# Where three conditioning vectors of the second layer are computed

**Profile.** The page is one execution under the profiler, slowest core; times in us unless marked ns, Lnnn a source line. Parts: engine busy times, 40 slices in busy tenths (PEclk is TensorE's granted clock), DMA queues, the critical chain, the costliest instruction groups (busy, mean ns, idle before and its releaser), DMA issues.

```text
span 1265.6 us, 17322 instructions
## 1 busy us (share of the span) xinstructions
PE 1152.1 (91%) x6180; PEld 731.0 (58%) x6180; DVE 554.5 (44%) x1348; ACT 322.6 (25%) x773; POOL 161.1 (13%) x195
## 2 busy tenths in 40 slices
PE   4899988999749999999987999998975999999997
PEld 2456746565546555555546888776563555555554
DVE  2069566421242445444552033486134244544444
ACT  3211233432222222222132011375022222122212
POOL 4100022000121111101101041300012111111100
PEclk9699997989869999999998999999976999999999
DMA  9869822583237999999955323200205999999992
GB/s 254 301 233 337 296 100 113 202 302 115 67 151 309 405 374 367 368 378 371 363 187 178 100 100 117 84 2 2 99 34 200 374 389 366 372 368 378 354 351 84
DMA packets 76711, 301.95 MB, mean 239 GB/s; under 512 B 5540, under 2 KB 34448, under 8 KB 52080
## 3 DMA queue, kind: packets, MB, share of 16 engines
q1 hardware_dynamic: 73392, 291.03, 61.7%
q0 software_dynamic: 2832, 8.61, 2.2%
q10 hardware_dynamic: 432, 1.57, 0.3%
HBM read 291.87 MB, written 9.32 MB: 238 GB/s over the span
## 4 chain that ended last, share of the span: by engine, by line
PE 83%; DMA 4%; DVE 4%; ACT 2%; POOL 2%; issue 2%; SPq 1%; POOLq 0%; ACTq 0%; DVEq 0%; PEldq 0%
PE banks L573 31%; PE banks L815 17%; PE banks L853 14%; PE banks L837 9%; PE banks L582 4%; PE banks L611 3%; DMA a<-in_ada_w_dram 2%; PE banks L826 2%; PE banks L620 2%; DMA a<-sorted_rows 1%; PE banks L628 1%; POOL sorted_rows L1768 1%; ACT hT L982 1%; DVE a L1237 1%; DMA sorted_rows<-a,idx_sorted 1%
## 5 line engine op out<-in xcount | busy, mean ns | idle before, releaser
L815 PE MATMUL banks<-ring,a 128*64 128x256 f32 x1984 | 224.9, 379 | 3.5 <-POOL a L1780 3.5
L815 PEld LDWEIGHTS banks<-ring,a 128*64 128x64 f32 x1984 | 144.8, 137 | 99.3 <-issue 39.1
L1300 DVE SCALAR_TENSOR_TENSOR xT<-banks,mod,xT 128x128 f32<-128x128 f32 (+1 forms) x512 | 172.4, 410 | 39.8 <-PE banks L853 38.9
L853 PE MATMUL banks<-a 128*128 128x384 f32 x512 | 182.3, 499 | 3.0 <-ACT a L1030 2.6
L573 PE MATMUL banks<-ring,hT 128*128 128x256 f32 (+1 forms) x720 | 155.2, 378 | 5.8 <-ACT hT L982 5.8
L573 PEld LDWEIGHTS banks<-ring,hT 128*128 128x128 f32 x720 | 135.4, 192 | 27.3 <-issue 8.6
L1237 DVE TENSOR_TENSOR a<-a,banks 64x256 f32<-64x256 f32 x64 | 27.1, 423 | 258.8 <-ACT a L1015 258.8
L573 PE MATMUL banks<-hT,ring 128*128 128x384 f32 x384 | 129.2, 499 | 1.4 <-ACT hT L982 1.4
L853 PEld LDWEIGHTS banks<-a 128*128 128x128 f32 x512 | 91.8, 189 | 61.1 <-ACT a L1030 4.3
L837 PE MATMUL banks<-ring,a 128*64 128x512 f32 x512 | 124.0, 605 | 1.7 <-issue 1.2
L1780 POOL COPY a<-a 128x512 f32 x62 | 62.0, 999 | 455.1 <-PE banks L815 417.3
(11 more groups left out here) (196 smaller groups left out, 1086.7 us busy)
## 6 DMA issues: line engine op xcount, KB each, us to landing
ring<-in_moe_w_gate_dram SPq DMA_DIRECT2D x64, 1024.0 KB, 6.3
ring<-in_moe_w_up_dram SPq DMA_DIRECT2D x64, 1024.0 KB, 8.6
ring<-in_moe_w_down_dram SPq DMA_DIRECT2D x64, 1024.0 KB, 6.9
ring<-in_ada_w_dram SPq DMA_DIRECT2D x44, 1024.0 KB, 7.9
ring<-in_od_w_qkv_dram SPq DMA_DIRECT2D x12, 1024.0 KB, 5.1
ring<-in_ev_w_in_dram SPq DMA_DIRECT2D x6, 1024.0 KB, 12.4
a<-sorted_rows SPq DMA_DIRECT2D x12, 512.0 KB, 6.6
a<-in_ada_w_dram SPq DMA_DIRECT2D x4, 1024.0 KB, 29.6
```

The source lines that it names most:

```text
L815: mm = pe.matmul(bank[1][ROWS * k:ROWS * k + ROWS, 0:FF], teT[n % BUFFERS][:, c, :], w[k][:, c, :], start=(c == 0), stop=(c == KD - 1), ti ...
L853: mm = pe.matmul(bank[4 + 2 * (r % 2) + i][:, 0:TOK], y_pair[q % BUFFERS][:, P * (2 * r + i):P * (2 * r + i + 1)], weights_at[q % BUFFERS] ...
L1300: ins = ve.scalar_tensor_tensor(out=xT[:, c, a:b], in0=bank[pair + k][:, a:b], scalar=mcol(l, 5, c, j), in1=xT[:, c, a:b], op0=ALU.mult, o ...
```

**Starting point.**

| | before |
|---|---|
| time, median of 3 runs | 1265.83 us (1257.63 to 1271.24) |
| span of the profiled execution, the only time it has | 1265.6 us |
| TensorE matmul busy | 1152.1 us (91%) |
| VectorE, ScalarE, GpSimd busy | 554.5, 322.6, 161.1 us |
| layer-0 attention, 203 to 286 us: TensorE busy | 78.05 of 83 us |
| router to codes, 352 to 378 us: TensorE busy | 9.98 of 26 us |
| moved by DMA | 301.95 MB, mean 239 GB/s |

**Task.**

```python
for l in range(DEPTH):
    mod = (jax.nn.silu(cond) @ P['ada_w'][l] + P['ada_b'][l])[:, None, :]
    sh1, sc1, g1, sh2, sc2, g2 = jnp.split(mod, 6, axis=-1)
    h = rms_norm(x, P['norm1_g'][l]) * (1 + sc1) + sh1
    ...
    x = x + g1 * out
    h = rms_norm(x, P['norm2_g'][l]) * (1 + sc2) + sh2
    x = x + g2 * hier_moe(h, P, l)
```

**Patch.** Vectors 3, 4 and 5 of layer 1 leave the attention steps; vectors 1 and 2 are now at steps 7 and 15. In layer 0 the sums of vector 3 stand before the router and its columns after the transposes of the tokens; the sums of vector 4 after the ranking and its columns after the codes; sums and columns of vector 5 after those. Their twelve weight pieces stand behind the output projection's and before the experts'. Layer 1 is as it was.

```diff
--- before.py
+++ after.py
@@ -104,7 +104,7 @@
 
 IN_BLOCKS = [("glu_a", (0, 1)), ("glu_g", (0, 1)), ("glu_a", (2, 3)), ("glu_g", (2, 3)), ("rest", 0), ("rest", 1), ("rest", 2)]
 ADA_AFTER_BLOCK = {1: (0, 2), 2: (0, 3), 3: (0, 4), 4: (0, 5), 5: (1, 0)}
-ADA_AT_STEP = {2 + 5 * i: (1, 1 + i) for i in range(5)}
+ADA_AT_STEP = {7: (1, 1), 15: (1, 2)}
 ADA_LAG = 3
 
 CONV_AT_STEP = {"mean": 8, "centre": 8, "squares": 9, "var": 11, "std": 11, "normed": 12}
@@ -199,13 +199,23 @@
         for c in range(KD):
             g.add(("out", l, c), "v")
         g.add(("sumsq", l, 1), "s")
+        if l == 0:
+            g.add(("ada", 1, 3), "s")
         g.add(("router", l), "v")
         for t in range(NT):
             for b in range(2):
                 g.add(("htok", l, t, b), "s")
+        if l == 0:
+            g.add(("adaT", 1, 3), "v")
         g.add(("rank", l), "v")
+        if l == 0:
+            g.add(("ada", 1, 4), "s")
         for i in range(NT):
             g.add(("codes", l, i), "s")
+        if l == 0:
+            g.add(("adaT", 1, 4), "v")
+            g.add(("ada", 1, 5), "s")
+            g.add(("adaT", 1, 5), "v")
         for i in range(PAIRS // P):
             for b in range(2):
                 g.add(("sorted", l, i, b), "vs"[b])
@@ -244,6 +254,9 @@
                 out.append((("w_qkv", b), ("qkv", b, 2)))
         for b in range(4):
             out.append((("w_o", l, b), ("out", l, 2 * b + 1)))
+        if l == 0:
+            for s in (3, 4, 5):
+                ada(1, s)
         out.append(("experts", l))
     return out
 
@@ -755,6 +768,8 @@
                                 mixed if b == 0 and c == 0 else None)
 
             def routing(l):
+                if l == 0:
+                    ada_sums(1, 3)
                 out = opened(("router", l))
                 pe.wait_ge(sem("router_loaded"), 64)
                 for t in range(NT):
@@ -765,6 +780,8 @@
                     for b in range(2):
                         turn(opened(("htok", l, t, b)), [hT[:, 4 * b + j, tile(t)] for j in range(4)])
 
+                if l == 0:
+                    ada_columns(1, 3)
                 out = opened(("rank", l))
                 pe.wait_ge(sem("chosen"), l + 1)
                 m = rt[:, M_BOTH, :].rearrange("p (t e) -> p t e", t=NT)
@@ -772,9 +789,15 @@
                     product(out[:, NE * t:NE * t + NE], [(ones[:, :], m[:, s, :]) for s in range(t)] + [(below[:, :], m[:, t, :])])
                 product(out[:, NE * NT:NE * NT + NE], [(ones[:, :], m[:, s, :]) for s in range(NT)], True)
 
+                if l == 0:
+                    ada_sums(1, 4)
                 pe.wait_ge(sem("diagonals_ready"), l + 1)
                 for i in range(NT):
                     product(opened(("codes", l, i)), [(ones[:, :], diagonals[:, 4 * i:4 * i + 4, :])], True)
+                if l == 0:
+                    ada_columns(1, 4)
+                    ada_sums(1, 5)
+                    ada_columns(1, 5)
 
                 for i in range(PAIRS // P):
                     pe.wait_ge(sem(f"sorted{i}_loaded"), 16 * (l + 1))
@@ -975,6 +998,8 @@
                 if l == 0 and w == 0:
                     for s in range(2):
                         ada_copy(0, s)
+                if l == 0 and w == 1:
+                    ada_copy(1, 3)
                 is_read(act, ("adaT", l, 3 * w + 1))
                 act.wait_ge(sem("scales_ready"), 2 * l + w + 1)
                 for c in range(KD):
@@ -1201,9 +1226,13 @@
                 for i, (src, dst, n) in enumerate(((gsub, gexp, NT * NG), (rs[:, R_D, :], rs[:, R_ED, :], NT))):
                     act.wait_ge(sem("exp_asked"), 2 * l + i + 1)
                     act.activation(dst, src, ACT.Exp).then_inc(sem("exp_given"), 1)
+                if l == 0:
+                    ada_copy(1, 4)
                 for i in range(NT):
                     is_filled(act, ("codes", l, i))
                     done(act.activation(pair_rows[:, 512 * i:512 * i + 512], psum(("codes", l, i)), ACT.Copy))
+                if l == 0:
+                    ada_copy(1, 5)
                 experts(l)
             act.wait_ge(sem("cache_stored"), 64)
             for b in range(2):
```

**Outcome.** The kernel now needs 0.85% more time.

The changed kernel takes 1277.51 us, the median of 16 runs, against 1266.55 us of the kernel before: a ratio of 1.0085, 95% interval 1.0059 to 1.0111, so 0.85% slower. One disturbed execution of 2937.93 us is left out of the ratio; without it the median is 1274.87 us. The 15 others lie in two groups: eight from 1268.2 to 1274.9 us with a mean granted clock of TensorE of 0.935 to 0.943 (1.0 is 2.4 GHz, 0.50 the 1.2 GHz level), and seven from 1280.1 to 1287.1 us with 0.926 to 0.929. The median of 1277.51 us lies in the gap between them; no run took that long. The kernel before had no such gap in the middle of its 65 runs, which spread from 1257.6 to 1275.2 us.

The account below looks back on a forecast made before the run. The prediction took TensorE to bound the layer-0 attention: 10 us saved there, against about 14 us of late issue and queueing in routing less 1 or 2 us, made plus 2 to 3 us, so 1268 us, range 1254 to 1280.

Parts of the forecast that it names:

- no change clear of 1%: Whole kernel: time within 1% of the kernel before, chance 0.66; faster by over 1% 0.16, slower by over 1% 0.18.
- The forecast's own sum: Whole kernel: 10 us saved in attention, about 14 us lost in routing, less 1 or 2 us, giving plus 2 to 3 us.
- The attention gives back 10 us: Layer-0 attention: two sums (8 us) and three picks (5.3 us) leave the chain, less 3 us for uncovered softmax steps.
- The first two moved vectors fit into TensorE's idle time before the router and before the codes: Routing stage: TensorE idles 5.5 us before the router and 8.8 us before the codes, so these cost nearly nothing.
- The third, behind the codes, holds back four pieces (4 MB) of expert weights on SyncE: Routing stage: its weights free the last four ring slots, so sorted-row loads leave at about 379 us instead of 374.0.
- the sorted rows queue 11 us behind them: Routing stage: 4 MB of expert weights at about 2.7 us per MB hold the sorted rows back by 11 us.
- 14 us in all: Routing stage: late issue and queueing of the sorted-row loads together cost about 14 us.
- Less 1 or 2 us for a TensorE that has idled less: Routing stage: 1 or 2 us come off the 14 us cost because TensorE has idled less.
- The other side, 1258 us, if the rows don't queue: Routing stage: only late issue counts, 4 us against 10 to 13 saved, giving 1258 us; no separate chance given.

**Why the prediction was right in its time and where its steps failed.**

The forecast was 1268 us with a range of 1254 to 1280, and no change clear of 1%. The time, 1277.51 us against 1266.55 and 0.85% slower, lies in it, near its upper end. Luck has a part in that. The runs of the changed kernel lie in two groups, and the median in the gap between them; seven of the 15 undisturbed runs took 1280.1 us or more, beyond the range, and the median of all 37 that were timed in the end, 1280.62 us, is just outside it. The forecast's own sum is loose, too: sorted rows that leave 4 to 5 us late and then queue for 11 us make 15 to 16 us, not 14, and with its other terms plus 3 to 5 us, not 2 to 3.

The main cause: the moved vectors shift their weights and the experts' first weights into the stage where the token rows are stored in expert order and loaded back, and this stage, from the first row store to expert 1, grows from 28.2 to 46.5 us, by 18.3, while the attention that the vectors left saves 11.2 us at best. It is shown from both sides: holding 6 MB of expert weights until the ranking in the kernel before, with no vector moved, made the store of the rows take 21.1 us instead of 11.0 and the kernel 0.77% slower; leaving out 4 MB of loads in the changed kernel, with the same work on the engines, took a part of the store from a median of 14.9 us to land to 4.3 and the stage from 46.5 to 40.9 us.

The second cause decides the median. In 23 of 37 runs of the changed kernel, all of 1278.8 us and more, TensorE's mean granted clock was 0.926 to 0.931 (in the 14 shorter ones 0.935 to 0.944, and in the kernel before eight of 49 runs had 0.931 or less). The one trace of such a run has it at 1.2 GHz for longer in the attention, which took 77.8 us at a granted clock of 0.73 instead of 69.1 at 0.88; the saving is then 2.5 us. A trace of a longer run with 4 MB of loads left out has 77.9 us at 0.73. For a run at the lower clock the stretches of that trace make 16.9 us more in the stage, 1.1 more in the projection and norm and 2.5 less in the attention, 15.5 us in all; the longer group's runs, with a median of 1281.4 us against 1267.4 of all 65 runs of the kernel before, are 14.0 us longer. For a run at the higher clock they make 18.3 - 11.2, some 7 us, and the shorter group, with a median of 1270.8, is 3.4 us longer. The 4 us between lie for the most part ahead of the attention, in code that the change leaves alone, as far as the traces tell: it began at 205.3 us in the one trace of the kernel before and at 202.8 and 199.5 in the two of the changed kernel at that clock; within the changed kernel the start varies by 4.0 us.

Point by point:

- *The attention gives back 10 us, 8 of row sums and 5.3 of column picks off its chain of waits, less 3 us for steps that the sums had covered.* Right in mechanism and size at the higher clock: by its shares the chain lost 8.1 and 5.4 us, and the attention became 11.2 us shorter. The step that failed is taking one value: the term did not ask what TensorE's clock does when its filler leaves. With three matmul fillers of a vector's form put back and nothing loaded, all four runs kept a mean clock of 0.935 to 0.941, above that of the longer group, but the fillers cost what the clock costs: the attention took 77.2 us and the kernel 1281.76 us.
- *The first two moved vectors fit into TensorE's idle time before the router and before the codes.* Right: their sums ran at 319.9 and 345.0 us, and the way from the output projection to the first row store stayed at 77.2 us, 77.3 before. That holds for the engines; what the second one's weights set free is in the next point.
- *The third, behind the codes, holds back four pieces (4 MB) of expert weights on SyncE, and the sorted rows queue 11 us behind them; 14 us in all.* The step that failed is what is held, and how much. SyncE had issued the weights at 366 us, as forecast once the 14 us are taken off by which this trace is ahead, but the rows were not yet stored: it waited 12.0 us for the store, and after that the sorted rows came in 4.1 us, with no queue. The forecast had overlooked four more pieces, which the second vector's sums release just as the store begins, at 348.7 to 350.8 us. With 4 MB of loads left out, so that none went out as the store began, the forecast chain appeared as told: the rows were stored in time, the loads of sorted rows left 5.4 us later after the first row store than before and queued 11.7 us behind the weights instead of 3.5, and the stage was 12.7 us longer. With one vector put back, so that four pieces moved beside the store and none later, the store took 20.3 us and the stage was 9.2 us longer. So 14 was about the price of the half that had been seen, and 18.3 is that of the whole.
- *Less 1 or 2 us for a TensorE that has idled less.* Not seen: TensorE then waited 16.0 us for the sorted rows, instead of 5.5, with a granted clock of 0.55 in the 12 us before they left, and from the first transpose to expert 1 it took 13.5 us, 13.7 before.
- *The other side, 1258 us, if the rows don't queue.* In the changed kernel they hardly did (4.1 us), but the store ahead of them had grown by 18.0 us. Putting the sorted rows ahead of the expert weights in the changed kernel shortened the store to 17.0 us, with the first sorted rows there 3.3 us later, but the stage was still 41.1 us, because the first expert then waited for its weights. The time was 1275.48 us, 1.0043 times the kernel before.

The Trainium skill, in "DMA: Bandwidth & Descriptors", section "Issuing engines are not separate DMA queues", says that transfers of all issuing engines run on the same 16 DMA engines and interleave. The traces agree: GpSimd's store of 3.1 MB took 11.0 us alone and 29.0 us with SyncE's loads beside it, at a DMA share of 0.96 to 1.02. In "TensorE: Matmul & The Clock Gate", section "A second HAM failure mode: psum-queue depth-cycling", it tells of a kernel whose short idle gaps between groups of matmuls make the clock go back and forth. This case agrees in that the clock goes back and forth: over 6 us its mean in the trace of a longer run was 0.50, later 1.00, and 0.50 again in the last 18 us of the attention. That idle gaps are the reason is not shown: in the kernel before, with TensorE busy for 76.5 of 80.4 us, the attention was at 0.87.

Left open: how the time ahead of the attention lies in the kernel before, of which there is one trace, and what decides, run by run, at which level TensorE goes through the attention: traces of one kernel with the same work in the attention's first 6 us parted behind them, and a trace that fell to 0.50 there belonged to a run of 1275.22 us, of the shorter group.

**What to carry to other kernels.**

Work moved into an engine's idle time brings its transfers along, and with buffers given out in a fixed order it pushes back every transfer behind it: list what the DMA moves in the new place, in MB, and not only whether the engine has room. Here the engine time fitted, but 8 MB of weights came to move in the same 29 us as a store of another engine that the change never touched, and the store waited. And what looks like load on the bounding engine may also keep up its clock, so that taking it away saves its full time in some runs only: look at the spread of the runs and their mean granted clock, not at one trace.

**What the runs showed of the hardware that was not expected.**

The same instruction list of the attention took 69.1, 73.0 and 77.8 us in traces of one kernel, at mean granted clocks of 0.88, 0.81 and 0.73, while the busy time of VectorE and ScalarE in it stayed within 1 us; the kernel's runs form two groups whose medians, 1270.8 and 1281.4 us, lie about 11 us apart. A row store in six indirect DMAs, of which a part landed in a median of 3.7 us alone, needed 14.9 us per part beside 8 MB of weight loads, while the DMA engines together moved a mean of 429 GB/s in the last 12 us of it.
